# Each group of PE columns makes its own column block over the whole depth of a weight, in a fused SSM, latent-attention and expert-retrieval layer

### What does this kernel compute?

```
h  = layer_norm(x)
z  = h @ w_in                    # u_ssm 1024 | c_q 512 | c_kv 512 | k_r 64 | g_attn 2048 | g_ssm 2048
q  = rms_norm(c_q) @ w_uq        # 16 heads of 128 (no rotation) + 64 (rotated)
kv = rms_norm(c_kv) @ w_ukv      # 16 heads of 128 (keys) + 128 (values)
attn = chunk_causal_attention(q, k, v)               # 256 x 2048
y    = gelu(s5_ssm(u_ssm, ...));  ssm = y * sigmoid(y @ w_glu)
merged = sigmoid(g_attn) * (attn @ w_proj_attn) + sigmoid(g_ssm) * (ssm @ w_proj_ssm)
h  = layer_norm(alpha * h + merged @ w_out)
q  = h @ w_pq; scores against 2 x 128 keys per head, 8 heads; the 16 best of the pairs
out = layer_norm(alpha * h + sum over experts of gate * gelu(h . u[e]) * v[e])
```

### What was edited?

Each piece of the wide stages (gate_a, gate_s, q_nope, value, proj_a, proj_s, out) now holds one chunk of 128 rows of the weight in its whole width of 2048 columns; group j takes the columns of block j, and all four groups have the same 32-token stationary chunk p. The bank is accumulated over all parts of the stage, and its four bands are four different column blocks of 512; nothing is left to sum. q_rope and glu (width 1024) hold two chunks each, so two bands remain to sum (twos). q_lat, q_abs and peer stay. The number of pieces and bytes is the same, and so is that of the matmuls on pieces.

For the gates, proj_s, proj_a and out there is no fold any more: ScalarE takes the sigmoid of the gates straight from the accumulator (128x512), VectorE multiplies proj_s and proj_a by them there, a new step mix_T adds the two products (VectorE), turns the sum by four transposes (TensorE) and copies it to mixT (ScalarE), and only then can the first piece of out be used. VectorE adds the residual straight from the accumulator. q_nope, value and glu have one fold each. The rotation of q works on 64 partitions with half the elements in each. PLAN is changed from the fourth line on: both q_rope pieces come before q_nope, four q_nope pieces are followed by one fold, cx comes after three of them instead of two, the q_abs and glu pieces follow, and one proj_s piece fewer comes ahead of scores.

```diff
-ROWS = {"q_lat": (1, 4), "gate_a": (4, 4), "gate_s": (4, 4), "q_rope": (2, 1), "q_nope": (4, 1), "q_abs": (4, 1),
-        "value": (4, 1), "proj_a": (4, 4), "glu": (2, 2), "proj_s": (4, 2), "out": (4, 4), "peer": (4, 4)}
+ROWS = {"q_lat": (1, 4), "gate_a": (1, 16), "gate_s": (1, 16), "q_rope": (1, 2), "q_nope": (1, 4), "q_abs": (4, 1),
+        "value": (1, 4), "proj_a": (1, 16), "glu": (1, 4), "proj_s": (1, 8), "out": (1, 16), "peer": (4, 4)}
+WIDE = {"gate_a", "gate_s", "q_nope", "value", "proj_a", "proj_s", "out"}
+PAIRED = {"q_rope", "glu"}
+IN_PLACE = {"gate_a": "A", "gate_s": "A", "proj_a": "D", "proj_s": "D", "out": "D"}
...
-kv bu q_nope bu q_rope kv q_rope kr q_nope kr_fold cx q_nope q_abs*2 kr_T kv_T q_nope q_abs q_rope_T kv_T
-glu*2 q_abs glu*2 proj_s scores probs_T proj_s*2 probs_T proj_s*4 out_lat*3 proj_s out_lat value*4
-proj_a*3 own proj_a*5 gains*2 proj_a*8 out*16 norm h_T h_rep
+kv bu q_rope bu q_rope kv q_nope kr q_nope kr_fold q_nope cx q_nope kr_T kv_T fold q_rope_T kv_T q_abs*2
+glu q_abs glu q_abs glu*2 fold scores probs_T proj_s*2 probs_T proj_s*3 out_lat*3 proj_s out_lat proj_s
+value*4 proj_s own fold proj_a*8 gains*2 proj_a*8 mix_T out*16 norm h_T h_rep
...
                         act.wait_ge(*block_used(stage, b))
-                        act.activation(part[n % 2][:], acc[n % 2][:], ACT.Copy).then_inc(s_part, 1)
+                        if stage in IN_PLACE:
+                            act.activation(sig[stage][:], acc_of(stage, b)[:], ACT.Sigmoid).then_inc(s_acc["A"], 1)
+                        else:
...
+                            act.activation(part[n % 2][:], acc_of(stage, b)[:], ACT.Copy).then_inc(s_acc["A"], 1)
...
+                elif kind == "mix_T":
+                    copy_small(st, mixT[:].rearrange("p c t -> p (c t)"), small_of(st)[:])
...
+                    elif stage in ("proj_s", "proj_a") and p == ROWS[stage][1] - 1:
...
+                        dve.tensor_tensor(gate_of[:], acc_of(stage, b)[:], gate_of[:],
+                                          ALU.mult).then_inc(s_acc["D"], 1)
+                    elif stage == "out" and p == ROWS[stage][1] - 1:
...
+                        dve.scalar_tensor_tensor(res[:], res[:], ALPHA, acc_of(stage, b)[:], ALU.mult,
+                                                 ALU.add).then_inc(s_acc["D"], 1)
...
+                elif kind == "mix_T":
...
+                    dve.tensor_tensor(sig["gate_s"][:], sig["gate_s"][:], sig["gate_a"][:],
+                                      ALU.add).then_inc(s_mix, 1)
...
-                                k = qnT[:, 4 * b + j, :] if stage == "q_abs" else source[stage](4 * p + j)
+                                k = (4 * b + j if stage == "q_abs" else p if stage in WIDE
+                                     else 2 * p + j // 2 if stage in PAIRED else 4 * p + j)
...
+                    elif stage in ("q_abs", "q_nope", "value"):
+                        for c in range(4):
+                            last = pe.transpose(o[:, c * P:(c + 1) * P], sums[:, c * P:(c + 1) * P], ident)
+                    elif stage == "glu":
+                        for c in range(4):
+                            last = pe.matmul(o[:, 2 * TO * c:2 * TO * (c + 1)], sums[:, c * P:(c + 1) * P], twos,
+                                             start=True, stop=True)
...
+                elif kind == "mix_T":
+                    o = next_small(st)
+                    pe.wait_ge(s_mix, 1)
+                    for c in range(4):
+                        last = pe.transpose(o[:, c * P:(c + 1) * P], sig["gate_s"][:, c * P:(c + 1) * P], ident)
```

More of the change, by code:

```diff
@@ L67 @@
 EIGHTS = STILES // 8
-ROWS = {"q_lat": (1, 4), "gate_a": (4, 4), "gate_s": (4, 4), "q_rope": (2, 1), "q_nope": (4, 1), "q_abs": (4, 1),
-        "value": (4, 1), "proj_a": (4, 4), "glu": (2, 2), "proj_s": (4, 2), "out": (4, 4), "peer": (4, 4)}
-BY_VECTOR = {"proj_a", "proj_s", "out", "cx", "spread", "kr_fold", "norm"}
+ROWS = {"q_lat": (1, 4), "gate_a": (1, 16), "gate_s": (1, 16), "q_rope": (1, 2), "q_nope": (1, 4), "q_abs": (4, 1),
[3 more added lines that the diff above has]
+IN_PLACE = {"gate_a": "A", "gate_s": "A", "proj_a": "D", "proj_s": "D", "out": "D"}
+BY_VECTOR = {"cx", "spread", "kr_fold", "norm"}
 PLAN = """
@@ L98, in schedule @@
         name, _, n = word.partition("*")
+        if name == "fold":
+            steps += unfolded
+            unfolded = []
+            continue
         for _ in range(int(n or 1)):
@@ L108, in schedule @@
             steps += unfolded
-            unfolded = [("fold", stage, b)] if stage in ROWS and p == ROWS[stage][1] - 1 else []
+            ends = stage in ROWS and stage not in IN_PLACE and p == ROWS[stage][1] - 1
+            unfolded = [("fold", stage, b)] if ends else []
     return steps
@@ L116, with accumulators @@
 UNIT = {x: n for n, x in enumerate(UNITS)}
-BLOCK = {(s, b): n for n, (s, b) in enumerate([x[:2] for x in UNITS if x[0] in ROWS and x[2] == 0])}
+ENDS = [x[:2] for x in UNITS if x[0] in ROWS and x[2] == ROWS[x[0]][1] - 1]
+ACC_EMPTIER = {x: IN_PLACE.get(x[0], "A") for x in ENDS}
+ACC_NTH = {x: 1 + sum(ACC_EMPTIER[y] == ACC_EMPTIER[x] for y in ENDS[:n]) for n, x in enumerate(ENDS)}
+PARTS = [x for x in ENDS if x[0] not in IN_PLACE]
+PART = {x: n for n, x in enumerate(PARTS)}
+def accumulators():
+    holder, ended, banks, before = [None, None], [-2, -1], {}, {}
+    for n, (stage, b, p) in enumerate(UNITS):
+        if stage not in ROWS:
+            continue
+        if p == 0:
+            k = min((i for i in range(2) if ended[i] is not None), key=lambda i: ended[i])
+            banks[stage, b], before[stage, b] = k, holder[k]
+            holder[k], ended[k] = (stage, b), None
+        if p == ROWS[stage][1] - 1:
+            ended[banks[stage, b]] = n
+    return banks, before
+ACC_BANK, ACC_BEFORE = accumulators()
 SMALL = [s[1:] if s[0] in ("unit", "fold") else s for s in STEPS
          if s[0] in ("fold", "u_T", "q_lat_T", "kv_T", "kr_fold", "kr_T", "q_rope_T", "probs_T", "out_lat", "own", "cx",
-                     "norm", "row", "gains", "h_T", "keys", "spread") or s[:2] == ("unit", "kr")]
+                     "norm", "row", "gains", "h_T", "keys", "spread", "mix_T") or s[:2] == ("unit", "kr")]
 USE = {x: n for n, x in enumerate(SMALL)}
@@ L314, in block_used, with acc_of, acc_emptied, part_of @@
             return s_used, UNIT[(stage, b, ROWS[stage][1] - 1)] + 1
+        def acc_of(stage, b):
+            return acc[ACC_BANK[stage, b]]
+        def acc_emptied(block):
+            return s_acc[ACC_EMPTIER[block]], ACC_NTH[block]
+        def part_of(block):
+            return part[PART[block] % 2]
         def slot(g):
@@ L422, in _ @@
                     src = small_of(use)
-                    if stage in ("gate_a", "gate_s"):
-                        copy_small(use, sig[stage][:, 4 * b:4 * b + 4, :].rearrange("p c t -> p (c t)"),
-                                   src[:, 0:4 * TO], ACT.Sigmoid)
-                    elif stage == "q_lat":
+                    if stage == "q_lat":
                         act.wait_ge(s_tab, 3)
@@ L1012, in _ @@
                       "out": lambda k: mixT[:, k, :], "peer": lambda k: hT2[:, k, :]}
-            needs = {("gate_s", 0): (s_hT, 4), ("gate_s", 1): (s_hT, 8), ("gate_s", 2): (s_hT, 12),
-                     ("gate_s", 3): (s_hT, 16), ("q_rope", 0): emptied(("q_lat_T", 0)), ("glu", 0): (s_y, 1),
-                     ("value", 0): emptied(("out_lat", LC - 1))}
-            for n in range(4):
-                needs["proj_a", n] = emptied(("value", n))
-                needs["proj_s", n] = s_ssm, n + 1
-                needs["out", n] = s_mix, n + 1
-                needs["peer", n] = emptied(("h_T", 0))
+            needs = {("q_rope", 0): emptied(("q_lat_T", 0)), ("glu", 0): (s_y, 1), ("proj_s", 0): (s_ssm, 1),
+                     ("value", 0): emptied(("out_lat", LC - 1)), ("proj_a", 0): emptied(("value", 0)),
+                     ("q_abs", 0): emptied(("q_nope", 0)), ("out", 0): emptied(("mix_T", 0)),
+                     ("peer", 0): emptied(("h_T", 0))}
+            needs.update({("gate_s", n): (s_hT, n + 1) for n in range(KC)})
             pe.wait_ge(s_const, 16)
@@ L1311, in _ @@
                     if b == 0:
-                        pe.wait_ge(s_part, len(BLOCK))
+                        for block in ENDS[-2:]:
+                            pe.wait_ge(*acc_emptied(block))
                         pe.wait_ge(s_scaled, 1)
```

153 lines of the change are left out of this document (69 added, 84 removed).

### What did one profiled run look like?

One profiled execution on the slowest core, in us unless ns is written; L12 is line 12 of the kernel. 1 busy time (PEld: TensorE's weight loads), 2 busy tenths in 40 slices (PEclk: granted clock), 3 DMA queues, 4 the chain that ended last, 5 costly groups with the idle time before them and its releaser, 6 DMA issues.

```text
span 623.0 us, 6183 instructions; the slowest of 8 cores (613.8 to 623.0 us)
## 1 busy us (share of the span) xinstructions
PE 420.6 (68%) x2358; PEld 179.8 (29%) x2358; DVE 225.7 (36%) x577; ACT 98.5 (16%) x193; POOL 210.4 (34%) x240
## 2 busy tenths in 40 slices
PE   0899999989999797999776567674105404503654
PEld 0544444563554445474220002332000000000000
DVE  6830000432379702000000012668999173074002
ACT  3620302103102462222000003211000000000000
POOL 0299898500006710000000000032566385286310
PEclk9999999967999899999656666765555555555556
DMA  7999999999977799999999999999999999999993
GB/s 233 341 346 341 331 335 336 346 336 340 320 238 211 280 309 334 341 336 341 339 328 348 339 341 342 327 339 340 337 341 338 327 343 343 336 337 347 341 330 144
DMA packets 28175, 200.93 MB, mean 323 GB/s; under 512 B 3273, under 2 KB 3529, under 8 KB 3826
## 3 DMA queue, kind: packets, MB, share of 16 engines
q1 hardware_dynamic: 18576, 132.10, 63.3%
q0 software_dynamic: 9216, 67.11, 31.5%
q10 hardware_dynamic: 354, 1.32, 0.7%
HBM read 200.26 MB, written 0.26 MB: 322 GB/s over the span
## 4 chain that ended last, share of the span: by engine, by line
PE 34%; DMA 31%; DVE 12%; POOL 12%; issue 9%; SPq 1%; ACT 1%; POOLq 0%; DVEq 0%; ACTq 0%
DMA ring<-in_stream 25%; PE bank L1063 9%; PE bank L1074 8%; POOL ring L606 7%; POOL extra L606 4%; DVE junk L988 3%; PE bank L1114 3%; PE bank L1153 3%; DMA extra<-in_experts_v,idx 2%; PE bank L1084 2%; DMA ring<-in_experts_v,idx 2%; DVE z_own L784 2%; PE bank L1059 2%; PE bank L1222 1%; PE bank L1238 1%
## 5 line engine op out<-in xcount | busy, mean ns | idle before, releaser
L606 POOL DMA_INDIRECT extra<-in_experts_u,idx x18 | 26.5, 1473 | 210.7 <-DVEq L977 184.8
L1323 PE MATMUL bank<-ring,wd 128*32 128x512 f32 x160 | 37.6, 1031 | 47.3 <-DMA ring<-in_experts_v,idx 47.3
L1063 PE MATMUL bank<-ring,hT 128*32 128x512 f32 x416 | 61.5, 698 | 7.9 <-DMA ring<-in_stream 7.9
L1323 PE MATMUL bank<-extra,wd 128*32 128x512 f32 x96 | 23.2, 1060 | 64.2 <-DMA extra<-in_experts_v,idx 64.2
L1074 PE MATMUL bank<-ring,hT 128*128 128x512 f32 x128 | 56.1, 593 | 0.9 <-DMA ring<-in_stream 0.9
L988 DVE SCALAR_TENSOR_TENSOR junk<-ring,h_rep 128x2048 f32<-128x2048 f32 x14 | 32.1, 2292 | 41.2 <-DMA ring<-in_experts_u,idx 40.2
L406 ACT ACTIVATE part<-bank 128x512 f32<-128x512 f32 x41 | 24.4, 595 | 135.2 <-PE bank L1063 125.6
L988 DVE SCALAR_TENSOR_TENSOR junk<-extra,h_rep 128x2048 f32<-128x2048 f32 x18 | 41.3, 2295 | 8.2 <-DMA extra<-in_experts_u,idx 7.5
L606 POOL DMA_INDIRECT ring<-in_experts_v,idx x20 | 36.1, 1804 | 22.3 <-issue 20.4
L1114 PEld LDWEIGHTS bank<-early,part 128*128 128x128 f32 x240 | 34.2, 218 | 29.8 <-issue 26.1
L1114 PE MATMUL bank<-early,part 128*128 128x32 f32 x240 | 36.8, 301 | 4.8 <-ACT part L406 4.8
(11 more groups left out here) (278 smaller groups left out, 598.4 us busy)
## 6 DMA issues: line engine op xcount, KB each, us to landing
ring<-in_stream SPq DMA_DIRECT2D x122, 1024.0 KB, 17.7
x<-in_x SPq DMA_DIRECT2D x2, 1024.0 KB, 9.0
bc_in<-in_ssm_bc SPq DMA_DIRECT2D x1, 1024.0 KB, 15.3
keysT<-in_keysT ACTq DMA_DIRECT2D x1, 1024.0 KB, 13.5
ring<-in_kr SPq DMA_DIRECT2D x1, 512.0 KB, 5.4
ring<-in_experts_v,idx POOLq DMA_INDIRECT x20, 14.8
extra<-in_experts_u,idx POOLq DMA_INDIRECT x18, 14.7
out<-res SPq DMA_DIRECT2D x1, 256.0 KB, 2.1
```

What stands on the lines that cost most here:

```text
L606: pool.indirect_dma_start(out=slot(g)[:], out_offset=None, in_=a["experts_" + w], in_offset=at_).then_inc(s_gath[g % SLOTS], 16)
L1063: last = pe.matmul(o, k, w[:, 512 * j:512 * (j + 1)], start=p == 0, stop=p == parts - 1)
L1323: last = pe.matmul(acc[0][TO * c:TO * (c + 1), :], wd[b % 2][:, i, :], slot(g)[:, 512 * c:512 * (c + 1)], start=False, stop=n == PAIRS * P ...
```

### How long did it take before?

| | us |
|---|---|
| median of 3 runs | 643.61 |
| the runs | 642.55, 643.61, 656.40 |
| span of the slowest core (6) in the profiled execution | 623.0 |
| spans of the 8 cores | 613.8 to 623.0 |
| median less that span | 20.6 |

### What happened to the run time?

The edit saved 1.6% of the run time.

The changed kernel takes 633.48 us (median of 4 runs, 631.87 to 635.74); the kernel before, on the same chip, took 642.55, 643.61, 656.40 and 658.80. Some executions fall into a second, slower state, in which a die or both have a lower clock, and the ratios given here compare the others alone (of before the first two). The ratio is 0.984, with an interval of 0.981 to 0.988: some 10 us faster, where 1.9 were forecast. The time lies just under the lower end of the range given, 634, and within 2% of before.

What follows compares the result with a forecast made beforehand. Bound by a stream of 200.93 MB, 588 us at 342 GB/s, plus losses at start, dip and end. Span 623.0 - 1.9 = 621.1, with 20.6 around it, gives 641.7 us; own range 638.5 to 644.5, with rivals 634 to 649.

Steps and rivals of the forecast that it cites:

- Folds before 128 us: Six gate folds ahead of 128 us save some 6 us of PE, but PE waits for the stream there: worth 0.
- the 20.6 us: Time taken to lie around the slowest core's span, added to the forecast span of 621.1 us to give 641.7.
- cx 1.06 us earlier: One gate fold ahead of the last carry goes, the chain behind is unchanged, so cx comes 1.06 us earlier, at 210.5.
- cx to scores 18.9 instead of 22.85: Fewer pieces, folds and transposes leave 16.9 us of work from cx to scores, plus 2 us of new waits.
- rival 2: Slower: PE's waits between 205 and 218 grow, the clock falls and stays down through q_abs and glu; 650.2 us, chance 0.14.
- The rotation on GpSimd: Rotation of q: ops of 1.43 us taken at half on 64x256, no later than q_rope_T; full length would add some 3 us.
- One load earlier costs 3.07: First piece behind the softmax is 63, not 64; its buffer's next load must come 3.07 us earlier: 5.0 - 3.07 = 1.9 gain.
- Behind the softmax, worth 0: Eight proj_s and value folds become one, some 7 us of PE between 250 and 282; stream full there, so 0.
- Rival 4: Full wait ahead of out, or an accumulator held over 16 pieces, stalls PE beyond the ring's cover: 5 to 15 us, chance 0.04.
- I expect all cores to look like core 6: Longer waits ahead of the carries put every core's carries at 1.2 GHz (10.51 us, not 5.57); costs the slowest nothing.
- Rival 1: Clock stays up through the carries in all cores, as in core 3: 643.6 - 8.3 - 1.9 = 633.4 us, chance 0.12.
- the signs named: Expected profile: scores near 229, cx near 210.5, 5 folds at L1114, 160-240 loss 14 or 15 us; wrong: slowest core's carries 5.6 us.

Runs made afterwards that it cites:

- chip A: Chip of the first four follow-up kernels: before again, before without the gates' folds, the changed kernel with eight idle folds, the changed kernel again; before takes 628.05 us.
- chip C: Chip of the last four follow-up kernels: before and the changed kernel again, and the changed kernel with two other carry orders; before takes 647.45 us.
- chips B and C: Chips of the second and last four follow-up kernels; B ran fillers in both kernels and middle or late idle folds in the changed one; before takes 653.23 and 647.45.
- the fifteen idle folds: Changed kernel with 15 dummy folds put back behind the softmax (proj_s, value, proj_a, out), output unchanged: 639.12 us, ratio to before 0.981.
- the filler: Wide idle matmuls and a ScalarE copy behind each of the first three q_lat pieces: 642.21 us (0.987) in the changed kernel; in before 659.28 against 653.23.

### Why was the prediction right about the direction and wrong about the size?

**The step that failed** is "Folds before 128 us ... there PE waits for the stream at the end of it, and the stream runs full. Worth 0". Where cores have 0.81 there, as six of eight do in the execution of after, TensorE doesn't wait and the folds are on the path: a fold takes up to 1.26 us, five stand ahead of the first carry and two more ahead of the last, 8.6 in all; 5.2 us showed at the first carry, 6.1 at the last and at cx. With them gone, waits of about 1 us come back. Cores without 0.81 show that the step was right for the profile it was read from: the first carry 118.2 and 118.0, no gain.

That is the largest of three misses. At 0.81 the gain is 11.8 us and the forecast was 1.9. Of the 9.9 between them 5.0 are folds ahead of cx (6.1 for 1.06), 2.2 are the stretch from cx to scores (6.2 for 3.95) and 2.6 are the load that comes one earlier (0.4 for 3.07).

**What let it fail** is the 20.6 us put down to "around" the span. Two microseconds are what lies there. The difference of 18.8 us was a message that the timed executions were of another kind than the profiled one. It need not be the clock alone, nor the same chip: from scores to the last gather the profiled execution takes 378.9 us in the mean of its cores, as before does on chip A, and on chip C it is 382.3 without 0.81 and 384.2 with it, though no core has 0.81 in that stretch. That the runs of before at 643 us were like the 0.81 ones is inferred: no trace of those runs exists, but after's own trace on that chip has six such cores, and on chips B and C every run of before has cores with a mean clock of 0.73 or less, below the 0.746 of core 6 in the earlier trace rows.

**cx 1.06 us earlier.** Not seen without 0.81 (213.0 and 213.2), where the clock takes it back; 6.1 us with it.

**cx to scores 18.9 instead of 22.85.** 18.1 to 19.3 us in all 24 cores of the three profiled executions of after. The sum was good; its parts were 1 us off each way, as TensorE idles 0.9 to 1.8 us there where 2 were taken. Before was worse in the cores with 0.81 than the 22.85 of the page: 23.0 to 27.1. The 27.1 are two cores in which the clock stays at 0.50 from 225 to 238; core 1 has 25.6 with only 3 us of it, and that part is open. The stay is the mechanism of rival 2, and it was in before, not in after, where the longest behind cx was 6.8 us. The rotation on GpSimd, which I had taken at half of 1.43 us, takes 0.71 to 1.17 a piece and isn't late.

**One load earlier costs 3.07.** From scores to the last gather it is 2.0 us more without 0.81, 0.4 with it, 1.2 in the means of chip A (378.9 and 380.2). So the term was too large in most cases, and right in kind: 4.6 us at scores left 2.6 at the end.

**Behind the softmax, worth 0.** Held, by the fifteen idle folds and by the share of 1.00 in 320 to 340 above. What out waits for, in core 3 of after:

```profile
322.29 1.76 PE L1094 MATMUL bank<-ring,attT 128*32 128x512 f32 x8 [0.56 <-DMA ring<-in_stream]
324.20 0.69 DVE L917 TENSOR_TENSOR sig_a<-bank,sig_a 128x512 f32<-128x512 f32 x1 [44.07 <-PE bank L1094]
324.99 0.69 DVE L952 TENSOR_TENSOR sig_s<-sig_s,sig_a 128x512 f32<-128x512 f32 x1
325.83 0.63 PE L1157 MATMUL bank<-early,sig_s 128*128 128x128 f32 x4 [1.78 <-DVE sig_s L952]
326.49 0.60 ACT L412 ACTIVATE mixT<-bank 128x512 f32<-128x512 f32 x1 [22.68 <-PE bank L1157]
327.24 1.94 PE L1094 MATMUL bank<-ring,mixT 128*32 128x512 f32 x8 [0.78 <-DMA ring<-in_stream]
```

From the end of proj_a at 324.05 to out's first piece it is 3.2 us (some 4 were forecast), under the ring's cover. Rival 4 had no part.

**The clock.** "I expect all cores to look like core 6" held for cores without 0.81: in after both of them carry at 0.50, on chip C all four of both kernels, on chip A five of eight. Removing work ahead of a wait did cost clock: on chip A one core fell with the gates' folds in place and five without them, in both kernels, and the filler shows the wait as the cause. The Trainium skill (TensorE: Matmul & The Clock Gate, Part 1: The HAM clock gate) describes the throttled state as the default, which activity releases. The trace agrees in that the clock falls behind the waits of 1.82 and 2.50 us; it differs in that the carries then keep PE busy for 10.50 us at 1.2 GHz without a release. What I had not counted on was a third rate. The same page and section tells of a limiter of peak current that takes a whole die to 13/16 of the clock, 81 per cent. The traces agree with the rate, 0.81, and differ on the reach, where the measurement decides: it takes pairs of cores here, with cores 6 and 7 of after and cores 2 and 3 of before on chip C free of it beside neighbours on the same die that had it.

**Rival 1** named 633.4 us, and that is what was measured, but by luck: its mechanism, a clock that stays up through the carries, is not what the traces show, and its sum uses the 20.6 us. What the traces show is the folds' own time ahead of the carries and between cx and scores. The range, said to reach to the first two rivals, stops short of both (634 against 633.4, 649 against 650.2). That the time came so near its end is luck as well.

Of the signs named: five folds of the old kind are left, as said, four of peer and glu's; scores near 229 and cx near 210.5 are right for cores 6 and 7 (226.5 and 228.6; 207.9 and 210.3) and 6 to 10 us early for the others; the carry block of the slowest core took 6.62 us, neither the 5.6 named as a sign of error nor the 10.5 expected; the stream lost in 160 to 240 is 11.6 us in core 3 and 9.2 in core 6, less than the 14 or 15 forecast.

### What carries over to other kernels?

Subtract the slowest span from the median of the timed runs before anything is costed. If more is left than other executions have around their span, the profile was taken under other conditions (here of the clock, and perhaps of the chip), and each wait it shows must be priced twice: as cover, and as gone. In a kernel bound by a stream, a stretch in which TensorE is only just quick enough is where a clock of 0.81 moves the bound from the stream to TensorE, and work removed there counts: here 6.1 of 8.6 us. And time freed ahead of a wait may come back as a lower clock: put real work into the waits, and judge the order by the slowest kind of core.

### What did the runs show of the chip that was not expected?

- The granted clock has a third value, 0.81, for some 155 us from 27 us on (41 in some cores), on four to eight cores of the executions on chips B and C, by pairs, different ones in each execution. Cores with it come to their last gather 16 us later in before (634.6 against 618.4) and 7 us later in after (622.8 against 615.9). On chip A it lasts 47 to 109 us, and before takes 628.05 us there against 653.23 and 647.45 on the others; some 5 us of that lie behind scores (378.9 against 384.2), where no core of before has it. What brings it to a pair of cores, and to one chip more than another, stays open.
- The matmuls of the carries (128x128 stationary, 64 columns moving) keep PE busy, and yet the clock stays at 0.50 for 13.7 to 34 us once it has fallen ahead of them. With the filler ahead of them it doesn't fall.
- Four matmuls of 128x32 with 128x512 moving in float32, one in each column group, take 1.06 us at 1.00, 1.26 at 0.81 and 1.93 at 0.50, in proportion to the clock.
